# An encoder layer on 8 cores: half the cores run the sequence reversed, so that four of seven other blocks need forward states alone

### What does this kernel compute?

```
bu = einsum("blgh,gph->blgp", u_c, b_bar)                  # u_c: 32 groups of 16 channels, 64 complex states
_, states = lax.associative_scan(_linear_combine, (a_seq, bu), reverse=reverse, axis=1)
return jnp.real(jnp.einsum("blgp,ghp->blgh", states, c_mat))
...
y_fwd = s5_direction(u_c, ..., False)     # own A, step, B, C for each direction
y_bwd = s5_direction(u_c, ..., True)
y = (y_fwd + y_bwd) + d_skip * uf
```

### What does the change do?

Cores 0 to 3 get the sequence reversed in time, and with it the parameters of the two directions exchanged and the taps of the convolution reversed; their output is turned back on the host. Core c then works as core 7-c would. So every core has its four farthest super-blocks on the side that only the forward states need.

For units 4 to 7 only forward states are made. Four far rounds take the place of eight: a round does 8 groups, and each product has 64 columns of weights and 64 chunks; the two farthest super-blocks go to partitions 0 to 63 of PSUM, the other two to 64 to 127. ScalarE moves a round with two operations of 128x512. `fold` works on two super-blocks for a far unit in place of four, and writes to `far` with one operation. After the folds the two halves are joined: `forward_powers` makes the powers of the forward states on all partitions and two further doublings, one step joins `far`'s two super-blocks, a copy brings the upper half's result to the lower, a step joins both, the near three are stepped through as before, and a last step adds the far state. The rounds of PE are placed anew: rounds 8 and 9 after value_gate(2) and (3), rounds 10 and 11 after 4 and 8 taps.

```diff
-TAP_CUTS = (0, 3, 6, 9, 12)
+TAP_CUTS = (4, 8)
+FAR_AT = {2: 8, 3: 9}
+NEAR, FAR = 3, 2
...
 def load_u(unit):
-                    sp.wait_ge(s["st_ready"], 4 * (unit - 1))
+                    sp.wait_ge(s["st_ready"], 2 * (round_of(unit - 2) + 1))
...
 def fold_unit(engine, link_, unit, b1, b2, levels):
-            n = (PAIR if pair else PAIR - OC) // SUP
+            n = FAR if pair else NEAR
...
 def evacuate_states(r):
+                if unit >= QUARTERS:
+                    for ri in range(2):
+                        act.wait_ge(s["st_ready"], 2 * r + ri + 1)
+                        act.activation(s_sb[:, unit % 2, ri, :, 0:FAR * SUP].rearrange("p g (w m) -> p g m w", w=SUP),
+                                       ps[:, 6 + ri, :].rearrange("p (g m w) -> p g m w", g=GQ, m=FAR), ACT.Copy)\
+                            .then_inc(s["st_evac"], 1)
+                    return
...
+            made = DR
+            for n, cut in enumerate(TAP_CUTS):
+                diagonals(range(made, cut + 2))
+                made = cut + 2
+                evacuate_states(10 + n)
+                lay_m(n)
+            diagonals(range(made, made + 6))
+            lay_m(2)
+            diagonals(range(made + 6, TAPS))
+            lay_m(3)
...
+            def forward_powers():
+                n = LEVELS + 1
+                for half in (slice(0, NP_), slice(NP_, P)):
+                    link(v.tensor_copy(qr_f[half, 0:n], qr_t[0:NP_]), False)
+                    link(v.tensor_copy(qi_f[half, 0:n], qi_t[0:NP_]))
+                for level in (n, n + 1):
+                    cmul(qr_f[:, level], qi_f[:, level, 1], qr_f[:, level - 1], qi_f[:, level - 1, 1],
+                         qr_f[:, level - 1], qi_f[:, level - 1, 1], [P, G])
+                    ts(qi_f[:, level, 0], qi_f[:, level, 1], -1.0)
...
             scan_runs(range(1, RUN // 2))
+            forward_powers()
             gate_conv(2)
             fold(4)
...
+            complex_step(far[:, :, :, 1], far[:, :, :, 0], LEVELS, slice(0, G), joined[:], k1[:], k2[:], [P, 2, G],
+                         (qr_f, qi_f))
+            lower = slice(0, NP_)
+            link(v.tensor_copy(nearer[lower], joined[NP_:P]))
+            complex_step(nearer[lower], joined[lower], LEVELS + 1, slice(0, G), joined[lower], k1[lower], k2[lower],
+                         [NP_, 2, G], (qr_f, qi_f), lower)
...
-            for n in range(1, NSUP):
+            for n in range(1, NEAR):
...
+            link(v.tensor_copy(sw[NP_:P, :, :, 0], near[NP_:P, :, :, NEAR - 1]))
+            complex_step(joined[lower], near[lower, :, :, NEAR - 1], LEVELS + 2, slice(0, G), sw[lower, :, :, 0],
+                         k1[lower], k2[lower], [NP_, 2, G], (qr_f, qi_f), lower)
...
 def chunk_states(r):
+                if r >= NEAR_ROUNDS:
+                    unit = r - QUARTERS
+                    q = unit % QUARTERS
+                    pe_.wait_ge(u_landed[unit % 2], 32 * (unit // 2 + 1))
+                    for ri in range(2):
+                        pe_.wait_ge(s["st_evac"], st_evacs(r - 1, ri))
+                        for g in range(GQ):
+                            for rows_, cols_ in ((slice(0, NP_), slice(0, BC)), (slice(NP_, P), slice(BC, PAIR))):
+                                last = pe_.matmul(ps[rows_, 6 + ri, g * BC:(g + 1) * BC], ef[:, ri, GQ * q + g, 0:NP_],
+                                                  u_sb[:, unit % 2, g, cols_], start=True, stop=True)
+                        last.then_inc(s["st_ready"], 1)
+                    return
...
             for m in range(CT):
                 value_gate(m)
-                if m:
-                    chunk_states(7 + m)
+                if m in FAR_AT:
+                    chunk_states(FAR_AT[m])
```

More of the change, by code:

```diff
@@ L184, in hybrid_encoder @@
         pt = sb("pt", [P, GQ, H, CH])
-        sup = sb("sup", [P, 2, G, NSUP])
+        near = sb("near", [P, 2, G, NEAR])
+        far = sb("far", [P, 2, G, FAR])
+        joined = sb("joined", [P, 2, G])
+        nearer = sb("nearer", [P, 2, G])
         k1 = sb("k1", [P, 2, G])
@@ L379, in hybrid_encoder, with step @@
         whole = slice(0, P)
-        def step(engine, link_, cur, prev, level, gs, o, b1, b2, shape):
-            pr = qr_t[:, level:level + 1, gs]
-            pi = qi_t[:, level, :, gs]
+        def step(engine, link_, cur, prev, level, gs, o, b1, b2, shape, powers=None, rows_=whole):
+            q_re, q_im = powers or (qr_t, qi_t)
+            pr = q_re[rows_, level:level + 1, gs]
+            pi = q_im[rows_, level, :, gs]
             if len(shape) == 4:
@@ L389, in step @@
             link_(engine.tensor_tensor(b1, b1, b2, ALU.add))
-            for parts, to in o:
-                link_(engine.tensor_tensor(to, cur[parts], b1[parts], ALU.add))
+            link_(engine.tensor_tensor(o, cur, b1, ALU.add))
         def fold_unit(engine, link_, unit, b1, b2, levels):
@@ L404, in fold_unit @@
                 if level:
-                    o = [(whole, cur)]
+                    o = cur
                 else:
-                    f0, r0 = (3, 0) if pair else (0, 4)
-                    o = [(slice(0, NP_), sup[0:NP_, :, gs, f0:f0 + n]), (slice(NP_, P), sup[NP_:P, :, gs, r0:r0 + n])]
+                    o = (far if pair else near)[:, :, gs, :]
                 of = lambda a: a.rearrange("p a g n -> p a (g n)")[:, :, 0:GQ * half]\
                     .rearrange("p a (g n) -> p a g n", g=GQ)
-                step(engine, link_, cur, prev, level, gs, o, of(b1), of(b2), [P, 2, GQ, half])
+                step(engine, link_, cur, prev, level, gs, o, of(b1), of(b2), [P, 2, GQ, half],
+                     (qr_f, qi_f) if pair else None)
         def low_part(engine, i):
@@ L655, in _ @@
                     diagonals(range(0, DR))
-            ahead = [DR, DR, *(cuts[n] + 1 for n in range(3, len(cuts) - 1)), cuts[-2] + 2]
[L657 to L661, removed]
-            diagonals(range(ahead[-1], TAPS))
-            lay_m(QUARTERS - 1)
+            made = DR
[8 more added lines that the diff above has]
+            lay_m(3)
             act.wait_ge(s["scanned"], 1)
@@ L1016, in scan_runs @@
                     cur = runs[:, :, :, :, k]
[L1017 removed]
+                    complex_step(cur, runs[:, :, :, :, k - 1], 0, slice(0, G), cur, b1, b2,
                                  [P, 2, G, OC // RUN])
@@ L1584 @@
     in_maps = []
-    padded = np.zeros((tokens + 2 * HALO, d_model), x.dtype)
-    padded[HALO:HALO + tokens] = x
-    for c in range(CORES):
-        m = dict(arrays)
+    for core in range(CORES):
+        back = core < CORES // 2
+        c = CORES - 1 - core if back else core
+        m = {**arrays, **turned} if back else dict(arrays)
+        x = given[::-1] if back else given
+        padded = np.zeros((tokens + 2 * HALO, d_model), x.dtype)
+        padded[HALO:HALO + tokens] = x
         start = c * own
@@ L1598 @@
             cyclic.reshape(tokens // UB, UB, kd // 2, 2, P).transpose(0, 2, 4, 3, 1).reshape(-1, P, 2 * UB))
-        mask = np.zeros((P, CORES - 1), np.float32)
-        for n in range(CORES - 1):
+        mask = np.zeros((P, NEAR), np.float32)
+        for n in range(NEAR):
             mask[:P // 2, n] = c + 1 + n >= CORES
-            mask[P // 2:, n] = c + CORES - 1 - n < CORES
-        m["small"] = np.ascontiguousarray(np.concatenate([{**small, "carry_mask": mask}[n] for n, _ in SMALL], 1))
+            mask[P // 2:, n] = c + NEAR - n < CORES
+        parts = {**(small_turned if back else small), "carry_mask": mask}
+        m["small"] = np.ascontiguousarray(np.concatenate([parts[n] for n, _ in SMALL], 1))
         in_maps.append(m)
```

78 lines of the change are left out of this document (42 added, 36 removed).

### What does the profiler show before the change?

One profiled execution on the slowest core, in us unless ns is written; L12 is line 12 of the kernel. 1 busy time (PEld: TensorE's weight loads), 2 busy tenths in 40 slices (PEclk: granted clock), 3 DMA queues, 4 the chain that ended last, 5 costly groups with the idle time before them and its releaser, 6 DMA issues.

```text
span 591.2 us, 7746 instructions; the slowest of 8 cores (574.6 to 591.2 us)
## 1 busy us (share of the span) xinstructions
PE 531.1 (90%) x2952; PEld 442.0 (75%) x2952; DVE 299.3 (51%) x650; ACT 297.1 (50%) x520; POOL 165.7 (28%) x82
## 2 busy tenths in 40 slices
PE   6996988997889988879639999699999999999996
PEld 4445767876767867758539864499999999988884
DVE  4189949899989599999962010331112121200003
ACT  3464546784663399997323721453334343453332
POOL 1300000000000000000000000357787878798881
PEclk8888989998998978989959989798889998889899
DMA  8666645815536423110031032625555554556531
GB/s 219 203 233 209 210 146 186 249 40 177 109 128 194 142 73 72 37 36 1 1 105 39 1 118 96 213 72 178 179 177 180 162 184 156 191 183 195 178 107 71
DMA packets 48309, 80.53 MB, mean 136 GB/s; under 512 B 23872, under 2 KB 29184, under 8 KB 48144
## 3 DMA queue, kind: packets, MB, share of 16 engines
q1 hardware_dynamic: 45680, 70.33, 38.3%
q10 hardware_dynamic: 2592, 9.70, 5.1%
HBM read 74.22 MB, written 5.80 MB: 135 GB/s over the span
## 4 chain that ended last, share of the span: by engine, by line
PE 60%; DVE 30%; DMA 4%; ACT 3%; issue 2%; SPq 0%; DVEq 0%; ACTq 0%
PE ps L1212 38%; PE ps L1430 5%; PE ps L1362 4%; DVE t L387 3%; DVE t L389 3%; DVE t L388 3%; PE ps L1455 3%; DVE s_sb L391 3%; DMA raw<-in_w_units 2%; PE ps L1269 1%; DVE pt L432 1%; DMA raw<-in_x_units 1%; PE ps L1453 1%; DVE x_lo L797 1%; PE ps L1325 1%
## 5 line engine op out<-in xcount | busy, mean ns | idle before, releaser
L417 POOL TENSOR_TENSOR w_lo<-raw,w_hi 128x1024 fp32r<-128x1024 f32 x66 | 158.0, 2408 | 397.7 <-ACT w_hi L477 397.6
L1212 PE MATMUL ps<-t_hi,w_hi 128*128 128x256 f32 x352 | 102.9, 292 | 0.0
L1212 PE MATMUL ps<-t_lo,w_hi 128*128 128x256 f32 x352 | 102.9, 292 | 0.0
L1212 PE MATMUL ps<-t_hi,w_lo 128*128 128x256 f32 x352 | 102.8, 292 | 0.0
L477 ACT ACTIVATE w_hi<-raw 128x1024 fp32r<-128x1024 f32 x66 | 67.3, 1055 | 37.1 <-PE ps L1212 31.5
L1212 PEld LDWEIGHTS ps<-t_hi,w_hi 128*128 128x128 f32 x352 | 71.7, 204 | 0.1
L1212 PEld LDWEIGHTS ps<-t_lo,w_hi 128*128 128x128 f32 x352 | 71.6, 203 | 0.0
L1212 PEld LDWEIGHTS ps<-t_hi,w_lo 128*128 128x128 f32 x352 | 71.3, 203 | 0.0
L1382 PE MATMUL ps<-cin,diag 128*128 128x256 f32 x248 | 59.3, 401 | 4.7 <-ACT diag L645 4.4
L1193 DVE TENSOR_TENSOR act_t<-act_t,ps 128x256 f32<-128x256 f32 x22 | 9.3, 422 | 105.4 <-ACT act_t L747 105.4
L1382 PEld LDWEIGHTS ps<-cin,diag 128*128 128x128 f32 x248 | 49.6, 203 | 13.2 <-ACT diag L645 5.1
(11 more groups left out here) (208 smaller groups left out, 915.8 us busy)
## 6 DMA issues: line engine op xcount, KB each, us to landing
raw<-in_w_units SPq DMA_DIRECT2D x87, 512.0 KB, 3.4
rows<-in_x_rows ACTq DMA_DIRECT2D x16, 512.0 KB, 5.1
raw<-in_x_units SPq DMA_DIRECT2D x15, 512.0 KB, 5.1
u_scratch<-u_st SPq DMA_DIRECT2D x16, 256.0 KB, 3.2
u_sb<-u_scratch SPq DMA_DIRECT2D x16, 256.0 KB, 4.4
m_in<-t_scratch SPq DMA_DIRECT2D x32, 64.0 KB, 2.3
x_cols<-in_x_columns ACTq DMA_DIRECT2D x1, 1152.0 KB, 9.3
xb<-in_x_own SPq DMA_DIRECT2D x2, 512.0 KB, 4.1
```

The lines of the kernel that those rows point to most:

```text
L417: engine.tensor_tensor(w_lo[:, i % RING, :], raw[:, n % RAW, :], w_hi[:, i % RING, :].bitcast(F32), ALU.subtract).then_inc(split_done[i % ...
L1212: last = pe_.matmul(o, l, r, start=start and n == 0, stop=stop and n == 2)
```

### How fast was the old version?

| what | value |
| --- | --- |
| timed runs, slowest core | 578.54, 578.8, 583.19 us; median 578.8 |
| profiled execution, span of its slowest core (core 1) | 591.2 us |
| profiled execution, spans of the others | 574.6 (core 4) to 590.9 us |
| busy, PE / VectorE / ScalarE / GpSimd | 90 / 51 / 50 / 28% of the span |
| mean granted clock, core 1 | 0.903 |

### What was expected?

VectorE's gapless stretch from the far folds to x_y was taken as the bound. Terms of 17.4, 2.2 and 0.8 sum to 20.4 us off 578.8, giving 558.4 us, range 553.5 to 568.

### What happened to the run time?

Run time went down by 2.8%.

The changed kernel takes 562.6 us in the median (560.1 to 565.2, 4 runs) beside 578.7 for the kernel before (576.5 to 583.2, 4 runs): a ratio of 0.972, 95% interval 0.969 to 0.976. Run again beside the kernel before it took 561.6 against 578.6, ratio 0.970 (0.966 to 0.975). A gain of 20.4 us was forecast; 16 to 17 came. All times of the experiments are medians over executions in which neither half of the chip (cores 0 to 3, 4 to 7) fell behind at a lower clock; of powers_twice, after_rows and u7_first there are none, so only the traces of their cores 0 to 3 are used, and no times.

What follows compares the result with a forecast made beforehand.

Steps and rivals of the forecast that it cites:

- The far folds: VectorE's fold(4) to fold(7): each drops from 11.93 to 7.6 us, 17.4 us less over the four.
- the carry: VectorE's mask and steps over super-blocks before the scan: a smaller mask and fewer steps, 0.8 us less together.
- What fold(4) waits for: ScalarE's unit 4 state evacuation: states ready at 197.5, so fold(4) starts at 199.4 instead of 201.62, 2.2 us earlier.
- The powers: forward_powers, new VectorE work between scan_runs(1 to 3) and gate_conv(2): 4.5 us, hidden by existing waits.
- The sum's last step: Everything behind x_y follows unchanged, so the 20.4 us come off the median of 578.8 in full.
- Order of PE, ScalarE and SP: Around the convolution: PE waits 5 us for unit 7, ends 7 us before the scan, then starts at half clock.
- PE did not come warm: Rival at the S5 outputs: PE keeps full clock, 2.5 us more go, 555.9 us; chance 0.18.
- The convolution did not become the bound: Rival: far records cost up to 0.12 us, convolution ends 9 us after the scan, 567.5 us; chance 0.14.
- rival 3: Slower: far-round products wait for each other, 0.29 us a record, about 610 us; loss from about 0.155; chance 0.04.
- rivals 2 and 3: Far records on PE dearer: up to 0.12 us (567.5 us, chance 0.14) or 0.29 (about 610 us, chance 0.04).

Runs made afterwards that it cites:

- powers_twice: Changed kernel with forward_powers made twice in a row; no time, traces only: gate_conv(0) to x_y 109.9 us on cores 0, 2 and 3, for 106.0.
- after_rows: Changed kernel with rows of t_hi and t_lo 288 columns apart again, no padding; no time, traces only: FFN 193.6 to 193.7 us on cores 2 and 3.
- u7_first: Changed kernel with unit 7's load of u ahead of load_toeplitz(1) on SP's queue; no time, trace only: gate_conv(0) to x_y 105.9 us for 106.0.
- after_padded: Changed kernel with four unused columns behind the constants, moving later SBUF tensors 32 bytes on to their old addresses; 559.9 us, ratio 0.967 to the kernel before.
- early_warm: Changed kernel plus four padding columns, forward_powers moved ahead of gate_conv(0), and 20 identity products on PE before the S5 outputs; 555.1 us, ratio 0.958.
- halves_apart: Changed kernel with a far round's eight products for partitions 0 to 63 first, then those for 64 to 127, not in turn; 561.6 us, ratio 0.970.
- fold_only: Kernel before with fold(4) to fold(7) folding only two of four far super-blocks, products, evacuations and order kept; 560.6 us, ratio 0.966.

### Why was the prediction right in its mechanism, and its gain 4 us too high?

*The far folds* (17.4 us) and *the carry* (0.8) were right: 18.6 measured together. A far fold takes 7.54 us for the 7.6 forecast, and the stretch of the folds gave 17.2; the carry saved 1.4 for 0.8.

*What fold(4) waits for* (2.2 us) was mis-sized: it measured 0.5. The powers took 4.3 us for 4.5, and the states were ready ahead of VectorE, as forecast, though by 4 us and not by 2, as ScalarE's copies were priced at 1.11 us and took 0.67. But the 201.62 from which I took it off came from a trace at a low clock: between gate_conv(0) and fold(4) PE's value_gate products set the pace, 24.5 us in that trace and 22.3 at the clock of most runs. The saving was taken as a difference between VectorE's time, which does not scale with PE's clock, and PE's, which does. powers_twice shows that nothing of the powers' cost is covered now.

*The sum's last step, that the rest follows unchanged,* failed by 3 us: 2.9 in the FFN, where products of the same shape come 1 to 3% further apart, and 0.5 ahead of it, inside the scatter of that stretch (79.5 to 82.6 us between cores). The edit of the mask and of t_hi's rows was read as bookkeeping, and only the instructions that wait for x_y were followed. after_padded takes the 2.9 back on seven cores; 1.7 of it is the address in the down projection.

Both misses made the forecast too low. Only 0.4 us more from folds and carry, and 0.5 from the stretch ahead of gate_conv(0), which scatters from core to core, went the other way.

*Order of PE, ScalarE and SP* came as forecast: far rounds of 2.09 us (forecast 2.2), a wait of 4.9 for unit 7 (5), PE standing 9.4 before x_y (7), and starting at half clock. u7_first shows that the wait was off the path.

*The rivals.* PE did not come warm; early_warm shows what that is worth, 2.4 us on the six cores where it came about. The convolution did not become the bound, since a record costs 33 ns; halves_apart shows that it would have been 53 in the other order, still not enough to reach the path. The border of rival 3, 0.155 us a record, leaves out the 5 us that rivals 2 and 3 let the wait for unit 7 absorb; with them it is 0.174. In fold_only, where the old order stayed, the convolution came level with the scan, at 16.4 us of gain, as the 15 us of PE's waiting in the earlier trace rows said it would.

### What carries over to other kernels?

Where one engine sets a long gapless stretch, halving its elements can be priced from the rows of the shapes half as large, and here came out to 1%; a saving that ends at another engine's time needs a trace at the clock of the timed runs. Changing the size of a small tensor moves every tensor behind it, so compare the rate of products that the edit doesn't touch, and try padding the small one if it fell. After such a gain look at the waits that used to hide small work: here they were gone, and moving 4 us of preparation into another wait, keeping PE busy while it waited, and the padding gave another 1% together (0.958 for 0.970).

### What did the runs show of the hardware that was not expected?

- Where operands lie in SBUF changes PE's rate: in the down projection a product comes every 226.7 ns with the tensors behind the constants at their old addresses (two layouts) and every 233.3 ns with them 32 bytes lower or higher (three layouts), at the same granted clock.
- Products with 64 columns of weights and 64 of float32 data: in turn on two column tiles, two records start within 7 ns of each other every 59 ns; on the same tile, one every 58 to 59 ns. Over a whole round that is 33 and 53 ns a record.
- PE's granted clock was still full after PE stood for 2.56 us (early_warm, core 1) and had fallen to half after it stood for 5.81 us (core 0).
- A PSUM copy on ScalarE of 512 elements per partition took 0.65 us on 128 partitions with two elements interleaved and 1.11 us on 64 partitions with four. Which of the two differences does it was not tried apart.
